# Constant matmuls into an unused PSUM bank at the waits of TensorE in the first stage

**Profiler page.** One profiled execution on the slowest core, in us unless ns is written; L12 is line 12 of the kernel. 1 busy time (PEld: TensorE's weight loads), 2 busy tenths in 40 slices (PEclk: granted clock), 3 DMA queues, 4 the chain that ended last, 5 costly groups with the idle time before them and its releaser, 6 DMA issues. The chain is left out here.

```text
span 3694.5 us, 40960 instructions
## 1 busy us (share of the span) xinstructions
PE 2313.7 (63%) x13200; PEld 1474.0 (40%) x13200; DVE 2315.3 (63%) x6515; ACT 784.2 (21%) x2109; POOL 2135.1 (58%) x2180
## 2 busy tenths in 40 slices
PE   7779478857799346656578558767799400333355
PEld 6668466635356035434245246544356100000011
DVE  3554987678714888877623798787723899444400
ACT  3322244222210423120210423222220410000000
POOL 0001354656655666667766665556656767677775
PEclk9889789878899678878689779778899755666587
DMA  4104789879999999999999999889999999999999
GB/s 169 38 19 162 295 314 356 328 293 361 347 359 409 391 348 410 390 351 408 381 408 409 406 356 399 308 312 374 364 371 409 382 354 410 409 409 404 410 409 359
DMA packets 356440, 1273.77 MB, mean 345 GB/s; under 512 B 44714, under 2 KB 51946, under 8 KB 351492
## 3 DMA queue, kind: packets, MB, share of 16 engines
q0 software_dynamic: 313344, 1140.99, 79.4%
q1 hardware_dynamic: 42884, 130.17, 9.4%
HBM read 1265.91 MB, written 4.31 MB: 344 GB/s over the span
## 5 line engine op out<-in xcount | busy, mean ns | idle before, releaser
L3120 POOL DMA_INDIRECT slots<-in_peer_expert_u,table x1010 | 991.7, 982 | 975.2 <-DVE table L2370 354.2
L3120 POOL DMA_INDIRECT slots<-in_peer_expert_v,table x1005 | 983.6, 979 | 449.7 <-issue 277.7
L1530 PE MATMUL ps<-slots,band 128*32 128x512 f32 x4020 | 717.2, 783 | 662.5 <-DMA slots<-in_peer_expert_v,table 583.7
L2497 DVE SCALAR_TENSOR_TENSOR slots<-slots,ps 128x1024 f32<-128x1024 f32 x557 | 662.6, 1217 | 154.4 <-DMA slots<-in_peer_expert_u,table 144.8
L1530 PEld LDWEIGHTS ps<-slots,band 128*32 128x32 f32 x4020 | 160.6, 129 | 1045.2 <-issue 1020.6
L2490 DVE SCALAR_TENSOR_TENSOR slots<-slots,xe 128x512 f32<-128x512 f32 x706 | 447.9, 687 | 55.4 <-DMA slots<-in_peer_expert_u,table 54.0
L901 PE MATMUL ps<-region_h,region_w 128*128 128x256 f32 (+1 forms) x1024 | 249.8, 402 | 13.5 <-DVE table L2461 13.5
L1470 PE MATMUL ps<-region_h,region_w 128*128 128x256 f32 (+1 forms) x1024 | 251.7, 399 | 0.0
L942 PE MATMUL ps<-arena,region_h 128*128 128x256 f32 (+5 forms) x1120 | 230.9, 384 | 22.6 <-ACT region_t L2659 18.8
L901 PEld LDWEIGHTS ps<-region_h,region_w 128*128 128x128 f32 x1024 | 199.9, 196 | 56.8 <-issue 13.7
L1470 PEld LDWEIGHTS ps<-region_h,region_w 128*128 128x128 f32 x1024 | 191.0, 191 | 75.7 <-issue 39.9
(11 more groups left out here) (502 smaller groups left out, 3823.3 us busy)
## 6 DMA issues: line engine op xcount, KB each, us to landing
region_w<-in_w_in SPq DMA_DIRECT2D x64, 512.0 KB, 7.1
region_w<-in_peer_w_query SPq DMA_DIRECT2D x64, 512.0 KB, 7.1
arena<-in_w_in SPq DMA_DIRECT2D x20, 1024.0 KB, 8.3
slots<-in_peer_expert_u,table POOLq DMA_INDIRECT x1010, 8.4
slots<-in_peer_expert_v,table POOLq DMA_INDIRECT x1005, 8.8
arena<-in_w_out SPq DMA_DIRECT2D x12, 1024.0 KB, 8.7
region_h<-in_w_out SPq DMA_DIRECT2D x4, 1024.0 KB, 7.8
region_v<-in_peer_sub_keys SPq DMA_DIRECT2D x8, 512.0 KB, 25.1
```

The costliest lines, as they stand in the source:

```text
L1530: mm = nc.tensor.matmul(ps[32 * j:32 * j + 32, 6 + half_, :], window(m % BAND, row), row_at((1, m), k.g)[:, half_ * 512:(half_ + 1) * 512] ...
L2497: V.scalar_tensor_tensor(rows, rows, 1.0, held, ALU.mult, ALU.mult, accum_out=own).then_inc(x_.u_free, 1)
L3120: G.indirect_dma_start(row_at(what, k.g), None, rows, bass.IndirectOffsetOnAxis(ap=numbers, axis=0)).then_inc(loaded[slot], 16)
```

**Timings so far.**

- time, median of 3 runs: 3701.83 us (3696.03 to 3703.29)
- profiled execution, its time: 3696.33 us
- its span in the trace: 3694.5 us
- TensorE matmul busy: 2313.7 us (63%)
- VectorE busy: 2315.3 us (63%)
- ScalarE busy: 784.2 us (21%)
- GpSimd busy: 2135.1 us (58%)
- HBM traffic: 344 GB/s over the span
- mean granted TensorE clock: 0.797

**Computes.**

```
h = rms_norm(x, norm_mix)
parts = split(h @ w_in)                      # one projection for the three mixers
o_a, new_gdn  = gated_delta_chunked(...)     # GDN: chunk of 64, triangular inverse, state
o_b, new_hgrn = hgrn2_chunked(...)           # HGRN2: gated linear attention
o_c = chunk_causal_attention(...)            # MLA: low-rank latents, masked softmax
x = x + concat(o_a, o_b, o_c) @ w_out
x = x + peer(rms_norm(x, norm_ffn), ...)     # 8 heads, top 16 of 128 x 128 experts

# peer, per block of tokens
q = xb @ w_query;  s = q . sub_keys;  eidx, gate = two-step top_k(s)
act = gelu(einsum('td,ted->te', xb, expert_u[eidx]))
y   = einsum('te,ted->td', gate * act, expert_v[eidx])
```

**Modification.** A helper issues matmuls of the identity with 256 columns of the constants table; their result is read by nobody. It is called only in the first stage (s == 0): 8 calls before the meeting ahead of GDN and 8 behind it, 7 before the meeting ahead of MLA and 11 behind it, 13 before the products of GDN, 7, 2 and 5 around the second tile's transposes, 2 and 12 before the two turns of MLA, 2 before its scores, and 4 before the transposes of routing.

```diff
+        def keep_warm(bank, n):
+            for _ in range(n):
+                nc.tensor.matmul(ps[:, bank, 0:256], ident, cst[:, 0:256], start=True, stop=True, skip_group_check=True)
...
-        def gdn_tensor(pe, g, e):
+        def gdn_tensor(pe, s, g, e):
...
             now = BEGINS[g]["gdn"]
+            keep_warm(4, 8 if s == 0 else 0)
             for j in range(8):
                 pe.wait_ge(q.square_ready, j + 1)
...
             mm.then_inc(q.gates_bank, 1)
+            if s == 0:
+                keep_warm(7, 13)
             pe.wait_ge(q.qk_ready, 8)
...
             turn_kv(0)
+            if s == 0:
+                keep_warm(7, 7)
             turn_gram(1)
+            if s == 0:
+                keep_warm(7, 2)
             turn_a(1)
             e.until(now + 11)
             turn_kv(1)
+            if s == 0:
+                keep_warm(7, 5)
             now += 15
...
-        def mla_tensor(pe, g, e):
+        def mla_tensor(pe, s, g, e):
...
             pe.wait_ge(q.loads, 64 if g == 1 else 32)
+            keep_warm(4, 11 if s == 0 else 0)
             pe.wait_ge(q.latent_ready, 1)
...
             def turn(k):
                 kind, which = items[k]
+                if s == 0:
+                    keep_warm(7, (2, 12)[k])
                 pe.wait_ge(q.rows_ready, k + 1)
...
+            if s == 0:
+                keep_warm(7, 2)
             pe.wait_ge(q.v_ready, KEYS[g])
...
             now = BEGINS[g]["route"]
+            if s == 0:
+                keep_warm(7, 4)
             norm_transposes(pe, q, g, lambda u: xb[:, u, :])
...
                 e.until(begins["gdn"])
+                if s == 0:
+                    keep_warm(7, 8)
                 meet(pe)
-                gdn_tensor(pe, g, e)
+                gdn_tensor(pe, s, g, e)
                 e.until(begins["mla"])
+                if s == 0:
+                    keep_warm(7, 7)
                 meet(pe)
-                mla_tensor(pe, g, e)
+                mla_tensor(pe, s, g, e)
```

**After the run.** New time over old: 0.995, so faster.

| | before | changed |
|---|---|---|
| time, median of 7 runs | 3697.38 us (3695.13 to 3704.44) | 3681.62 us (3672.01 to 3685.8) |
| ratio | | 0.995, 95% interval 0.9938 to 0.9962 |
| span of the profiled execution | 3694.5 us | 3679.8 us |
| TensorE matmul busy | 2313.7 us | 2342.5 us |

The medians differ by 15.8 us; the ratio, which is estimated from all runs, puts the gain at 18.5 us (14.0 to 22.9). The same kernel measured once more beside 15 runs of before gave 0.9969 (0.9956 to 0.9981), 11.5 us; that measurement is among the experiments.

What follows compares the result with a forecast made beforehand. With DMA engines 0.95 busy from 284 us on, savings ahead of the first gathers were taken to shift everything behind. Gains of 10.4 us, less 1 us at the first meeting, net about 9: 3693 us, range 3687 to 3700.

Steps and rivals of the forecast that it cites:

- first level of GDN's inverse: First level of the inverse in GDN: takes 8.24 us against 6.26 us for the next level, so 2.0 us saved.
- GDN's products and transposes: GDN's work before the inverse, mostly paced by VectorE: an estimated 2.3 us saved.
- MLA's first item: The 3.32 us group in MLA and the transposes before it: comes about 2.3 us earlier.
- MLA's second turn: The second turn of MLA in the first stage: put at 0.8 us saved.
- attention heads: TensorE is busy all 4 us at clock 0.50; at full clock ScalarE's chain takes over, saving 3 us.
- dummies at the first meeting: Eight calls cost 6.6 us at half clock, 3.6 at full; if it rises midway, the meeting comes 1 us late.
- first stage up to the first gather: The first 284 us, before any expert row is fetched: net saving of about 9 us.
- The step that failed: What is saved ahead of the first gathers moves everything behind it by as much; net about 9 us.
- The strong rival: Clock stays 0.50, all 81 calls overrun by some 0.38 us, time near 3715 us; slower by over 0.2% given 0.05.

Runs made afterwards that it cites:

- the halves of the change: Changed kernel with only the GDN calls, 3694.73 us, ratio 0.998; with only the MLA and routing calls, 3694.4 us, ratio 0.9974, each against the kernel before.

**Why the prediction had the direction and missed the time.**

The main cause of the gain is the clock. In the first stage's GDN and MLA, TensorE waits several us at a time (3.80, 5.52 and 9.82 us in the trace of the kernel before). In the longest of these waits the granted clock falls from 1.00 to 0.50: idle windows have 1.00 (243 to 246) and 0.63 (246 to 250), and that from 250 to 254, where work resumes, has 0.50. The matmuls behind such waits, some of them on the path, run at about half speed: a group of eight 128x128 records took 1.91 us instead of 1.06, and the first level of GDN's inverse 8.24 us where the next one took 6.26. The change puts 81 matmuls of 256 columns (162 records), dummies whose result nobody reads, into these waits, and with them the clock is 1.00 in each stretch of 10 us from 150 to 270. The clock over those mixers rises from 0.87 to 0.98 and they take 243.26 us instead of 253.33. With the same 81 calls narrowed to 8 columns the clock is 0.87 again, the mixers take 253.66 us and the kernel is as slow as before (0.9994, interval 0.9985 to 1.0003).

By terms, forecast beside the two traces, in us:

| term | forecast | measured |
|---|---|---|
| first level of GDN's inverse | 2.0 | 2.7 |
| GDN's products and transposes | 2.3 | 3.1 |
| MLA's first item | 2.3 | 1.8 |
| MLA's second turn | 0.8 | 0.9 |
| attention heads | 3.0 | 2.8 |
| dummies at the first meeting | -1 | -1.3 |
| output projection starts at half clock | 0 | -1.5 |
| first stage up to the first gather | 9 | 8.6 |

- The prediction had the first meeting 1 us late, because the clock is already 0.50 there and eight calls would take 3.6 us at full clock and 6.6 us at half in a wait of 4 us or a little more. It came 1.4 us late. The calls took 6.25 us: the clock is 0.50 in the window from 144 to 148 and 0.78 in that from 148 to 151, so it rose later than midway. But the wait was longer too: with these calls left out TensorE idles 4.95 us there. Without them, the calls behind the meeting overran instead.
- The gain of that first level was sized as its distance to the next one, which waits 0.66 us for VectorE behind its first group of matmuls. The first level has no such wait and takes 5.51 us in the changed kernel, at clock 1.00.
- Nothing was said of the output projection. In both traces of the whole change the clock is low as it begins (0.57 in the window from 272 to 276 of the first): its transposes take 3.60 and 3.41 us instead of 1.94, and the stretch from there to the first gather is 1.46 us longer. With the GDN calls alone or the MLA calls alone it didn't happen (1.94 us in both). That the first stage's sum came out at 8.6 us beside a forecast 9 is partly luck: the five gains measured 11.3 us where the forecast had 10.4, and this unforeseen 1.5 us made up for it.
- The step that failed is from the first stage to the whole. "I take what is saved ahead of the first gathers to move everything behind it by as much" was treated as exact, on one trace and a median of three, with a range of 6 us downward. The median came out at 3681.62 us, 11.4 us below the forecast 3693. Of this, 4.4 us is the start of the sum: the kernel before, 3701.83 us over three runs, has 3697.38 us over seven. The other 7 us are gain beyond the forecast 9, while the first stage gave only 8.6. The rest of the program isn't fixed: between two executions of the changed kernel the start-up differed by 2.2 us and the part behind the first gather by 6.2 us. In the first pair of traces those parts gave 6.1 us on top of 8.6. Measured again the gain was 11.5 us (7.0 to 16.3), which holds the forecast 9; the first measurement (14.0 to 22.9) does not.
- The strong rival, a clock that stays at half through the dummies, came true only for most of the eight calls ahead of the first meeting (6.25 us). Behind the meeting the window from 151 to 155 shows 1.00, and the next eight calls take 3.69 us.
- That the later stages magnify an earlier start was tried and not found. With 22 more calls on the path (9.1 us up to the first gather) the gain fell to 6.3 us (3.0 to 9.6), 12.2 us less than in the first measurement of the change and 5.2 us less than in the second.
- What stays open is a rest. That kernel was faster than before although its first gather came no earlier, and the halves of the change gained 7.4 and 9.6 us where the first stage gave 3.6 and 5.3. In all seven comparisons the gain lies above what the first stage saves up to the first gather, by 1.4 to 9.9 us, and by 2.5 us even with calls of 8 columns. Each saving is taken against the one trace of before, so a first stage that happened to be short in it would explain a part: two other traces show 1.2 us more ahead of the first meeting. The traces locate no gain behind the first gather (a mean of 3337.4 us in six kernels with 256-column calls, 3337.46 us before). Whether these calls also do something behind the first stage wasn't settled.

**What to carry to other kernels.**

Where the chain of work ran through TensorE and its granted clock was 0.50 behind a wait, discarded matmuls of 256 columns in the wait won back half-speed time here: the mixers took 243.26 us instead of 253.33, and 253.66 with 8 columns. Their number has to fit the wait at the clock they will meet. Price the gain window by window, from the same instructions at either clock, and count the calls at a meeting at half clock if the clock is already 0.50 there (eight took 6.25 us ahead of the first meeting, which came 1.4 us later, and 3.69 behind it). A gain of a few tenths of a per cent in a long program, here with the DMA engines 0.96 busy behind the first gather, needs repeats, of the kernel before too: the stretch that was changed repeated to between 0.3 and 1.2 us here, while the rest moved by 6 us and the median of before by 4 us.

**What the runs showed of the hardware.**

In these traces TensorE's busy time alone doesn't tell the clock. In the wait filled with 8-column calls TensorE is busy 3.78 of 4 us at clock 0.50, and over the mixers the kernel with 8-column calls has a clock of 0.87 at 228.77 us of busy time, the one with 256-column calls 0.98 at 226.74. The clock also falls with TensorE busy most of the time, around groups of 8-column matmuls in the HGRN2 levels: in the kernel before, the window from 140 to 144 has clock 0.66 with TensorE busy 3.24 of 4 us, and the next one 0.50 at 2.31. In the changed kernel the first of these groups takes 1.95 us and the second, the same 16 records, 3.58, with one gap of 0.76 us between them; the kernel before has the same two durations:

```profile
136.38 1.95 PE L947 MATMUL ps<-arena,region_h 128*128 128x8 f32 x16
138.26 0.65 PE L998 MATMUL ps<-state,region_w 128*64 128x128 f32 x4
139.67 1.11 PE L998 MATMUL ps<-state,region_w 128*64 128x128 f32 x4 [0.76 <-DVE state L1775]
140.72 3.58 PE L947 MATMUL ps<-arena,region_h 128*128 128x8 f32 x16
```

In idle waits the trace of before has both clocks: 1.00 in the window from 243 to 246, 0.63 from 246 to 250 and 0.50 from 148 to 152, each with TensorE busy 0.00 us. Filling a wait with calls was not enough by itself: in the kernel with 8-column calls the clock stayed at 0.50 with 3.78 of 4 us busy (144 to 148) and with 3.77 of 4 (151 to 155), while with 256-column calls it is 1.00 from 151 to 155, at 3.95 of 4 us.

Where the clock falls can differ between executions with the same TensorE instructions. Ahead of the first meeting it fell one group of 8-column matmuls earlier in two of the eight traces (2.66 and 2.73 us for the first group, 1.95 in the others), which were 1.2 us longer there. In the changed kernel it fell as the output projection began (transposes of 3.60, 3.41 and, without the first 8 calls, 3.42 us), and in the kernel with the MLA calls alone, with the same instructions from the meeting ahead of MLA on, it did not; changed first, then MLA calls alone:

```profile
272.14 3.60 PE L1429 MATMUL ps<-cst,region_t 128*128 128x128 f32 x16 [0.75 <-SPq L402]
```

```profile
279.84 1.94 PE L1420 MATMUL ps<-cst,region_t 128*128 128x128 f32 x16 [0.75 <-SPq L402]
```
